# The seats of an expert stand two slots apart instead of side by side

### What is the reference?

```python
p_group = jax.nn.softmax((xt @ w_rg) + b_rg); g_idx = argmax(p_group); p_g = max(p_group)
p_e = jax.nn.softmax(e_logits[of the group g_idx])
top_v, top_i = lax.top_k(p_e, 2)                     # two experts of the token's group
top_v = top_v / sum(top_v)                           # combine = p_g * top_v at these two, else 0
for g in range(N_GROUPS):
    hg = silu(einsum('nd,edf->nef', xt, w_g[g])) * einsum('nd,edf->nef', xt, w_u[g])
    y = y + einsum('nef,efd->nd', hg * combine[:, g, :, None], w_d[g])
h = h + y
```

### What was edited?

Seat s of an expert used to stand in slot s of the 64; now it stands in slot 2(s mod 32) + s div 32. Seats 0 to 31 thus take the even slots, and seats 32 to 63 the odd ones. The copies into `xs` and the comparison behind `pick` are written with rearranged access patterns; all else is as it was.

```diff
+        def seats_apart(rows):
+            return rows.rearrange("p k (b c) -> p k b c", c=2)
+
+        def in_turn(seats):
+            return seats.rearrange("p k (c b) -> p k b c", c=2)
...
             def expert_rows_hi(at, ks):
-                return act.copy(xs[:, ks, 0:SLOTS], xall[:, ks, bass.ds(at, SLOTS)])
+                return act.copy(seats_apart(xs[:, ks, 0:SLOTS]), in_turn(xall[:, ks, bass.ds(at, SLOTS)]))
...
             def picked(e):
                 for t in range(TT):
-                    ins = dve.tensor_scalar(pick[:, t, :], count[:, 1:SLOTS + 1], key[:, t, bass.ds(e, 1)], None,
-                                            ALU.is_equal)
+                    ins = dve.tensor_scalar(pick[:, t, :].rearrange("p (b c) -> p b c", c=2),
+                                            count[:, 1:SLOTS + 1].rearrange("p (c b) -> p b c", c=2),
+                                            key[:, t, bass.ds(e, 1)], None, ALU.is_equal)
...
             def expert_rows_lo(at, ks):
-                return dve.tensor_tensor(xs[:, ks, SLOTS:2 * SLOTS], xall[:, ks, bass.ds(at, SLOTS)],
-                                         xs[:, ks, 0:SLOTS].bitcast(F32), ALU.subtract)
+                return dve.tensor_tensor(seats_apart(xs[:, ks, SLOTS:2 * SLOTS]), in_turn(xall[:, ks, bass.ds(at, SLOTS)]),
+                                         seats_apart(xs[:, ks, 0:SLOTS].bitcast(F32)), ALU.subtract)
```

### Where does the old version spend its time?

One profiled execution on the slowest core, in us unless ns is written; L12 is line 12 of the kernel. 1 busy time (PEld: TensorE's weight loads), 2 busy tenths in 40 slices (PEclk: granted clock), 3 DMA queues, 4 the chain that ended last, 5 costly groups with the idle time before them and its releaser, 6 DMA issues.

```text
span 1526.2 us, 23043 instructions
## 1 busy us (share of the span) xinstructions
PE 1444.5 (95%) x6797; PEld 1004.7 (66%) x6797; DVE 1213.9 (80%) x1560; ACT 1027.5 (67%) x1337; POOL 290.4 (19%) x110
## 2 busy tenths in 40 slices
PE   6999999999998889999999999999999999999993
PEld 4998999989887655655655665555555555555551
DVE  4665455655654899999999999999989999999982
ACT  4563434334545588887888887788878887878772
POOL 3000000000000003000100103344433434353430
PEclk9999999999998899999999999999999999999997
DMA  9864455645455499999999999999999999999973
GB/s 209 223 160 123 133 138 146 160 137 186 175 184 194 200 403 399 418 420 420 416 418 419 419 415 420 421 419 418 410 420 413 417 411 416 415 414 415 413 303 119
DMA packets 172655, 486.86 MB, mean 319 GB/s; under 512 B 14049, under 2 KB 112417, under 8 KB 122289
## 3 DMA queue, kind: packets, MB, share of 16 engines
q1 hardware_dynamic: 168944, 478.52, 81.8%
q0 software_dynamic: 3376, 6.67, 2.3%
q10 hardware_dynamic: 288, 1.05, 0.2%
HBM read 477.80 MB, written 20.97 MB: 327 GB/s over the span
## 4 chain that ended last, share of the span: by engine, by line
PE 62%; DMA 27%; DVE 5%; issue 3%; ACT 2%; SPq 1%; DVEq 0%; ACTq 0%; POOLq 0%
DMA raw<-in_w_exp_gate_dram 24%; PE bank L1927 9%; PE bank L1948 8%; PE bank L1928 7%; PE bank L1660 6%; PE bank L1662 6%; PE bank L1661 6%; PE bank L1938 3%; DVE lo L436 3%; PE bank L1939 2%; PE bank L1872 2%; PE bank L1870 2%; PE bank L1871 2%; DMA raw<-in_w_exp_down_dram 2%; PE bank L1915 1%
## 5 line engine op out<-in xcount | busy, mean ns | idle before, releaser
L436 DVE TENSOR_TENSOR lo<-raw,hi 128x1024 fp32r<-128x1024 f32 x640 | 739.1, 1217 | 34.9 <-ACT hi L430 31.8
L430 ACT CAST hi<-raw 128x1024 fp32r<-128x1024 f32 x640 | 634.2, 1046 | 160.3 <-DMA raw<-in_w_exp_gate_dram 81.5
L1927 PE MATMUL bank<-hi,xs 128*128 128x512 f32 x1024 | 434.4, 424 | 31.6 <-DVE lo L436 31.6
L1928 PE MATMUL bank<-lo,xs 128*128 128x512 f32 x1024 | 405.5, 396 | 0.0
L394 DVE TENSOR_TENSOR lo<-raw,hi 128x1024 fp32r<-128x1024 f32 x130 | 158.5, 1225 | 186.9 <-ACT hi L386 186.7
L1927 PEld LDWEIGHTS bank<-hi,xs 128*128 128x128 f32 x1024 | 192.8, 188 | 164.2 <-DVE lo L436 124.9
L386 ACT CAST hi<-raw 128x1024 fp32r<-128x1024 f32 x130 | 135.7, 1048 | 180.0 <-PE bank L1662 141.1
L700 POOL DMA_INDIRECT token_sums<-yrow,idx x32 | 155.5, 4861 | 508.4 <-DVE yrow L1534 496.5
L1660 PE MATMUL bank<-uh,hi 128*128 128x272 f32 (+1 forms) x784 | 227.7, 290 | 2.9 <-DVE lo L394 2.9
L1948 PE MATMUL bank<-raw,hf 128*64 128x512 f32 x512 | 226.6, 595 | 0.0
L1661 PE MATMUL bank<-ul,hi 128*128 128x272 f32 (+1 forms) x784 | 224.5, 286 | 0.0
(11 more groups left out here) (314 smaller groups left out, 1192.7 us busy)
## 6 DMA issues: line engine op xcount, KB each, us to landing
raw<-in_w_exp_gate_dram SPq DMA_DIRECT2D x128, 1024.0 KB, 24.5
raw<-in_w_exp_up_dram SPq DMA_DIRECT2D x128, 1024.0 KB, 24.7
raw<-in_w_exp_down_dram SPq DMA_DIRECT2D x128, 1024.0 KB, 23.1
raw<-in_w_in_dram SPq DMA_DIRECT2D x48, 1024.0 KB, 6.2
raw<-in_w_out_dram SPq DMA_DIRECT2D x16, 1024.0 KB, 5.0
resid<-in_x_dram SPq DMA_DIRECT2D x1, 2048.0 KB, 9.1
resid<-in_x_dram POOLq DMA_DIRECT2D x1, 2048.0 KB, 11.2
out_dram<-res SPq DMA_DIRECT2D x4, 512.0 KB, 2.7
```

What stands on the lines that cost most here:

```text
L430: act.copy(hi[(u.h0 + s) % SPLIT][:, :], raw[u.slot][:, s * HALF:(s + 1) * HALF]).then_inc(hi_ready, 1)
L436: dve.tensor_tensor(lo[(u.h0 + s) % SPLIT][:, :], raw[u.slot][:, s * HALF:(s + 1) * HALF], hi[(u.h0 + s) % SPLIT][:, :].bitcast(F32), ALU. ...
L1927: pe.matmul(bank[b][:, :], x, part(hi[g], i % 2, 512), start=(q == 0 and i == 0), stop=False)
L1928: ins = pe.matmul(bank[b][:, :], x, part(lo[g], i % 2, 512), start=False, stop=(q == 3 and i == 3))
```

### How long did it take before?

| | before |
|---|---|
| time, median of 3 runs | 1528.24 us (1526.92 to 1528.55) |
| time of the profiled execution | 1528.2 us |
| its span | 1526.2 us |
| TensorE matmul busy | 1444.5 us (95%) |
| VectorE busy | 1213.9 us (80%) |
| ScalarE busy | 1027.5 us (67%) |
| GpSimd busy | 290.4 us (19%) |
| HBM read, written | 477.80 MB, 20.97 MB |
| DMA queue of the hardware-described transfers | 478.52 MB, 81.8% of 16 engines |
| DMA queue of the software-described transfers | 6.67 MB, 2.3% of 16 engines |

### Faster or slower?

Run time went down by 0.67%.

| | before | after |
|---|---|---|
| time, median of 5 runs each | 1528.24 us (1526.91 to 1528.55) | 1517.63 us (1515.34 to 1520.18) |
| ratio after to before | | 0.9933 (95% interval 0.9918 to 0.9949) |
| profiled execution, its span | 1528.2 us, 1526.2 us | 1520.03 us, 1518.2 us |

What follows compares the result with a forecast made beforehand. The prediction took weight transfers to bound the expert loop, with VectorE the next limit. Up to 39 us from the fullest DMA engine was capped at VectorE's 31.8 us of waiting and halved to 16 us: 1512 us, range 1497 to 1530.

Steps and rivals of the forecast that it cites:

- Transfers set the pace: Expert loop: weight units land 24.5 us after issue, steps last 30.95 us, so DMA queues are never empty.
- Rows dealt in blocks of four: Scatter: rows go to the 16 DMA engines in blocks of four, so four live rows share the first engine.
- those engines carry two rows: Scatter, seats two apart: two rows on the fullest engine, 1.26 us less, up to 39 us over 31 steps.
- The price of a row: Scatter: four packets of 0.157 us to a row of 8 KB, so 0.63 us of one DMA engine.
- The equal waits of 6.52 and 6.54 us: After scatters in two steps: read as four live rows on the first engine, sixteen packets taking turns with weight packets.
- The 16 us: VectorE in the expert loop: can return about the 31.8 us it waits at most; half of that counted on.
- The wait after a scatter: After each scatter: the wait shrinks by 1 us or more, off the path except at the very end.
- The copies at the same price: Copies into xs: the strided row copy is priced like the present 1.09 us, with no work added.
- rows were dealt by slot number modulo 16: Scatter rival: even slots use eight engines, two live rows instead of one, 0.63 us more per step, about 1548 us; slower 0.17.
- each packet went to whichever engine is next: Scatter rival: packets go to the next engine, so nothing changes; chance of a time within 0.2%: 0.19.

Runs made afterwards that it cites:

- the mirrored order: Seat s in slot 32(s mod 2) + s div 2, in copies and comparison, against the kernel after: 1573.91 us against 1529.02 us of the kernel before.
- the four-apart kernels: Seats four slots apart instead of two, against the kernel after: 1536.91 us (before: 1529.02); the scatter alone four apart, against the kernel before: 1535.15 us against 1527.31.

### Why was the prediction right in direction and partly in size?

**The main cause.** A step is the time from the issue of one expert's scatter to that of the next, and a turn is one visit of a DMA engine to the scatter between its weight packets, for at most two rows. The kernel became faster by 10.6 us because the rows that a scatter adds to DRAM share the DMA engines with the weight stream, and the fullest engine sets the step. With seats side by side that engine served the scatter in two turns in every step; with seats two apart it needs one, as long as the expert has at most 16 seats. Such a step went from 30.92 to 30.30 us. Among the 31 steps 17 belong to such experts: 17 x 0.6 = 10.2 us. (Six of the 17 lie in the first eleven steps, where the saving only keeps the lead of the weight stream and shows later.) With the comparison that places the scatter's rows changed alone, the kernel took 1516.34 us against 1529.02 before, so the copies into `xs` had no part in the gain; with no rows moved at all it took 1499.50 us. The forecast of 1512 us is 5.6 us from the measured 1517.63, but the sum behind it was not the sum of what happened: too large a gain in too many steps was cut down by a cap and a halving that measured something else. That the two nearly met is in part luck.

**Transfers set the pace: right, with a gap.** I argued that the weight transfers, not the engines, bound the expert loop. That holds for the later steps. In the first 11 or so a step was 29.56 us in both kernels, bound by VectorE and TensorE while the lead that the ring of 12 weight buffers gives was spent. Since the lead is spent in both, the sum is still what the transfers need, and a saving in an early step is paid out later.

**Rows dealt in blocks of four: right for the blocks, wrong for the number of engines.** I supposed sixteen engines with four neighbouring slots each. With the first seats put in slots 0 to 3 and 32 to 35 the kernel took 1573.91 us against 1529.02. One engine behind both blocks explains it, with four turns where sixteen engines would have given the two of before: 64 slots go to eight engines. The slower copies of that kernel (2.1 us each) do not explain it, for copies of 2.0 us alone took the kernel from 1527.31 to 1529.74 us.

**The step that was mis-sized: "those engines carry two rows".** I let the fullest engine go from four rows to two in every step, 1.26 us less each time and 39 us over 31 steps. From the 17th seat on the slots run into the second block of the same engines, which brings the second turn back: steps of experts with 19 to 32 seats stayed at 30.8 to 31.1 us. Such are 14 of the 31 steps. A step that did win gave 0.6 us, not 1.26.

**The price of a row: a misreading.** I read the 80 packets that the scatter queue moved from 1002 to 1011 us as four for each row, and took 0.63 us of an engine for a row. The scatter in that window moved 19 packets of 8 KB, and the other 61 are small (45 of 8 bytes, for the 45 slots without a seat, and 16 of 4). One 8 KB packet does take 0.63 us, but that the misreading gave this figure is luck: the small packets take almost no time, and 19 rows are nearly the 20 that I counted. And an engine runs two rows of a turn together: 0.63 us for both, not each. The unit of cost is the turn. When each row had a turn of its own, four slots apart, the kernel took 1535.15 us against 1527.31, though its fullest engine carried fewer rows than before (76 against 124 over the 31 steps). The equal waits of 6.52 and 6.54 us, which I took for four rows one after the other, were two turns each, for experts with 19 and with 9 seats.

**The 16 us.** I said that VectorE can return no more than the 31.8 us that it waits for ScalarE's casts, and counted on half. This cap, halved by judgement, is what brought 1512 us near 1517.63. It was no measure of the gain: with no rows moved the kernel won 29.5 us, and with the seats two apart 10.6. VectorE did get 9.4 us of waiting back, but the number of experts with few seats set that, not VectorE.

**The wait after a scatter: right only at the end.** I expected GpSimd's wait for a scatter to shrink by 1 us or more. It shrank by 0.6 us inside the loop (6.5 to 5.9) and by 1.07 us for the last wait of the loop (3.38 to 2.31), where no weights were left to compete.

**The copies at the same price: wrong, and hidden.** I priced the rearranged copies into `xs` like the plain ones. ScalarE's cast went from 1.07 to 1.33 us and VectorE's subtraction from 1.22 to 1.27. With copies four apart and the scatter untouched they took 2.04 and 1.95 us, and the kernel 1529.74 us against 1527.31: slack took nearly all of it.

**The rivals.** If rows were dealt by slot number modulo 16, seats two apart would have put two live rows instead of one on half of the engines and made their steps longer; the late steps of experts with up to 16 seats went from 30.92 to 30.30 us. If each packet went to whichever engine is next, nothing would have changed, and the comparison behind the scatter alone changed 12.7 us.

### What carries over to other kernels?

When a stream keeps all DMA engines busy, a small transfer beside it costs what it adds to its fullest engine, in turns there and not in bytes: here 4 MB of rows held back a stream of 403 MB, so that a late step took 30.9 us with them and 29.56 without. Choose which rows of a scatter are live so that each engine gets them in as few turns as possible, and count turns for the sizes that occur, since a layout that helps up to 16 rows may do nothing for 18. If a change in layout touches compute and transfer, run each part alone: here one part was the whole gain, and the other mostly ate slack.

### What did the runs show of the hardware?

- As far as the starts of the packets and the step times tell, a DMA engine serves the scatter in turns between weight packets, 0.93 us from one turn to the next (0.63 us for the rows, 0.30 us for a weight packet). A turn holds at most two rows, of slots two apart in a group of four (0 and 2, or 1 and 3), and costs 0.6 us of the step with one row as with two (steps of about 30.3, 30.9, 31.6 and 32.2 us for one to four turns). Why the pairs are these is not shown by any run. The Trainium skill, page "DMA: Bandwidth & Descriptors", section "Queues, rings and completion order", says that an engine alternates between the queues it has work for, whole packets at a time; the turns seen here agree.
- Copies get slower with the interleave, by another factor on each engine: for 1024 elements per partition ScalarE's cast takes 1.07, 1.33 and 2.03 us with seats side by side, two apart and four apart, and VectorE's subtraction 1.22, 1.27 and 1.94 us. Here the source is read in jumps; the mirrored order, where the destination is written in jumps, cost 2.12 and 2.06 us.
- A slot that the scatter skips still sends a packet, of 8 bytes and about 0.01 us: every scatter of 64 slots shows 64 packets of 8 KB or 8 bytes and 16 of 4 bytes.
- GpSimd's scatter instruction mostly lasts either about 1.97 us or 7.21 us in different steps of one kernel, and the addition behind it about 0.4 or 5.5 us. It does not set the step: with the scatter four apart, steps of 30.29 and of 32.23 us both have 7.21 us, and with the copies alone four apart the early steps of 29.9 us have it too. What switches it was not tried.
- TensorE's granted clock fell to 0.50, 1.2 GHz, for 3.4 or 6.8 us in some late steps of the mirrored and the four-apart kernels. Ahead of one of them TensorE was busy for 8.31 of 10 us at 2.4 GHz. In the mirrored kernel the steps with such a stretch of 6.8 us took 32.71 us, and those without any 32.17 us.
